# The largest of experts 1 to 7 placed last, with 192 places: 64 of them as plain fp32 products on halves of the TensorE array

## The diff under test

There are now ordinary passes for seven experts (and their overflow passes), and then one last, larger one (`expert(items, True)`), for the expert of 1 to 7 with the most tokens. It takes 192 tokens: 128 as before and 64 more ("side"), which come straight from the unsplit fp32 weights in the ring, in two matmuls of 256 columns per row: one writes partitions 0 to 63, the other 64 to 127. Each works on 64 columns of the array. Overflow passes remain for an expert over 128 tokens (over 192 for the largest). The routing arithmetic on VectorE is longer, the side tokens have their own gather, activation, turn and store, and in the last pass a ring slot is freed by TensorE's last use of it, not by VectorE's split. Expert 0 is always an ordinary pass.

```diff
+SIDE = 64
+SMALL = EXPERTS - 1
+BIG_UP, SIDE_UP, SIDE_Y = 1, 3, 7
 # VectorE: routing
             link(dve.tensor_copy(count, ps[:, MISC, G * EXPERTS:(G + 1) * EXPERTS]))
-            link(TS(is_over, count, float(P), None, ALU.is_gt))
+            link(STT(key8, count, float(EXPERTS), desc0, ALU.mult, ALU.add))
+            link(dve.tensor_reduce(top, key8[:, 1:EXPERTS], X, ALU.max))
+            link(TT(big, key8, top.to_broadcast([P, EXPERTS]), ALU.is_equal))
+            link(TS(cap, big, float(SIDE), float(P), ALU.mult, ALU.add))
+            link(TT(is_over, count, cap, ALU.is_gt))
...
+            TS(items, rank[:, EXPERTS - 1:EXPERTS], float(SMALL), None, ALU.add)
             link(TT(order, is_over, rank, ALU.mult))
...
 # VectorE: a pass
+                        up = BIG_UP if big else b + 1
                             link(STT(sg, th, 1.0, ps[:, b, :], ALU.add, ALU.mult))
-                            STT(hid_tok, sg, 0.5, ps[:, b + 1, :], ALU.mult, ALU.mult).then_inc(act_done, 1)
+                            STT(hid_tok, sg, 0.5, ps[:, up, :], ALU.mult, ALU.mult).then_inc(act_done, 1)
+                            if big:
+                                n = ROW // 2
+                                dve.wait_ge(side_tanh, q + 1)
+                                STT(side_sg, side_th, 1.0, ps[:, SIDE_UP, 0:n], ALU.add, ALU.mult).then_inc(side_chain, 1)
+                                dve.wait_ge(side_chain, q + 1)
+                                STT(side_tok, side_sg, 0.5, ps[:, SIDE_UP, n:2 * n], ALU.mult, ALU.mult
+                                    ).then_inc(side_done, 1)
...
 # SyncE: loads of the last pass
+            big = sp.value_load(plan[0:1, P_BIG:P_BIG + 1], min_val=1, max_val=EXPERTS - 1)
...
+                    sp.wait_ge(stage_used, loads * CUTS + i * (2 * SLOTS) + (ST_MOE + CUTS + 2 * (j - SLOTS + 1)))
+                    expert_stage(None, big * FC + i * SLOTS + j, j)
...
 # TensorE
+            def side(bank, col, tokens_64, w, start, stop):
+
+                n = ROW // 2
+                for h in range(2):
+                    ins = pe.matmul(ps[h * SIDE:(h + 1) * SIDE, bank, col * n:(col + 1) * n], tokens_64, w[:, h * n:(h + 1) * n],
+                                    start=start, stop=stop)
+                return ins
...
+                    raw = ring[:, slot(ST_MOE + r // PER), r % PER * ROW:(r % PER + 1) * ROW]
                     if kind == "down":
...
                         ins = product(ps[:, YB + half, :], hid_hi[:, q % 2, c], hid_lo[:, q % 2, c], w,
                                       (q, k) == (0, 0), (q, k) == (GROUPS - 1, GC - 1))
+                        if big:
+                            if (k, half) == (0, 0):
+                                pe.wait_ge(side_hid_ready, q + 1)
+                            ins = side(SIDE_Y, half, side_hid[:, q % 2, k % 2, k // 2, :], raw, (q, k, half) == (0, 0, 0),
+                                       (q, k, half) == (GROUPS - 1, GC - 1, 1))
                     else:
-                        ins = product(ps[:, 2 * (q % 2) + (kind == "up"), :], hg_hi[:, k, :], hg_lo[:, k, :], w,
-                                      k == 0, k == KD - 1)
+                        up = kind == "up"
+                        if big and up and k == 0 and q >= 1:
+                            pe.wait_ge(side_hid_ready, q)
+                        bank = BIG_UP if big and up else 2 * (q % 2) + up
+                        ins = product(ps[:, bank, :], hg_hi[:, k, :], hg_lo[:, k, :], w, k == 0, k == KD - 1)
+                        if big:
+                            if r == 0:
+                                side_gather()
+                            if not up and k == 0:
+                                if q == 0:
+                                    pe.wait_ge(side_x_ready, 1)
+                                else:
+                                    pe.wait_ge(side_done, q)
+                            ins = side(SIDE_UP, int(up), side_x[:, k, :], raw, k == 0, k == KD - 1)
...
+            with pe.Fori(0, items) as i:
+                expert(i, False)
+            expert(items, True)
```

More of the change, by code:

```diff
@@ L162 @@
 ITEMS = EXPERTS + OVER
-ZEROED = ITEMS + 1 + OVER
+SIDE = 64
+SMALL = EXPERTS - 1
+P_ITEMS, P_EXPERT, P_BIG, P_LOADS, P_ALL = 0, 1, SMALL + OVER, SMALL + OVER + 1, SMALL + OVER + 2
+YG_ZERO = SMALL + 2
+ZEROED = ITEMS + 1 + ITEMS + 2 - YG_ZERO
 def mlstm_conformer_kernel(nc, vecs, consts, rowc, x_in, pos, w_gate, w_router, mix, ff, moe, c0, norm_out,
@@ L204, in mlstm_conformer_kernel @@
         first = ExitStack()
-        plan_f = sb("plan_f", P, 8)
-        plan = ctx.enter_context(nc.sbuf_tensor("plan", [1, 8], mybir.dt.int32))
+        plan_f = sb("plan_f", P, P_ALL)
+        plan = ctx.enter_context(nc.sbuf_tensor("plan", [1, P_ALL], mybir.dt.int32))
         dest = ctx.enter_context(nc.sbuf_tensor("dest", [P, 2 * 2 * G], mybir.dt.uint32))
         xg = nc.dram_tensor("xg", [(ITEMS + 1) * P, D], f32)
-        yg = nc.dram_tensor("yg", [(ITEMS + 1) * P, D], f32)
+        yg = nc.dram_tensor("yg", [(ITEMS + 2) * P, D], f32)
         work = first.enter_context(nc.sbuf_tensor("work", [P, WORK], f32))
@@ L283, in mlstm_conformer_kernel @@
         over = carve(4, EXPERTS)
+        ranks = carve(7, EXPERTS)
+        one_of = carve(4)
+        side_x = carve(KD, SIDE)
+        side_th, side_sg, side_tok = carve(ROW // 2), carve(ROW // 2), carve(ROW // 2)
         assert at[0] <= 2 * HEADS * T
@@ L295, in mlstm_conformer_kernel @@
         has, who = carve(more), carve(more)
+        side_y = xn[:, 0, 0:ROW]
+        side_hid = xn[:, 0, ROW:2 * ROW].rearrange("p (q c h t) -> p q c h t", q=2, c=2, h=2)
         picked = ring[:, 0:2, 0:G * D].rearrange("p j (g n) -> p j g n", g=G)
@@ L369, in mlstm_conformer_kernel @@
         all_stored = sem("all_stored")
+        side_in, side_turned, side_x_ready = sem("side_in"), sem("side_turned"), sem("side_x_ready")
+        side_tanh, side_chain, side_done = sem("side_tanh"), sem("side_chain"), sem("side_done")
+        side_hid_turned, side_hid_ready = sem("side_hid_turned"), sem("side_hid_ready")
+        side_y_ready, side_y_stored = sem("side_y_ready"), sem("side_y_stored")
         xi_in, yg_stored, picked_in = sem("xi_in"), sem("yg_stored"), [sem("picked_in0"), sem("picked_in1")]
@@ L435, in _ @@
                 expert_stage(m, m, m)
-            with sp.Fori(1, (EXPERTS - 1) * FC // SLOTS) as i:
+            with sp.Fori(1, FC // SLOTS) as i:
                 for j in range(SLOTS):
@@ L442, in _ @@
             sp.wait_ge(plan_ready, 1)
-            items = sp.value_load(plan[0:1, 7:8], min_val=1, max_val=1 + OVER)
-            with sp.Fori(0, items) as k:
-                e = sp.value_load(plan[0:1, bass.ds(k + 1, 1)], min_val=0, max_val=EXPERTS - 1)
+            loads = sp.value_load(plan[0:1, P_LOADS:P_LOADS + 1], min_val=SMALL - 1, max_val=SMALL - 1 + OVER)
+            with sp.Fori(0, loads) as k:
+                e = sp.value_load(plan[0:1, bass.ds(k + P_EXPERT, 1)], min_val=0, max_val=EXPERTS - 1)
                 with sp.Fori(0, FC // SLOTS) as i:
                     for j in range(SLOTS):
-                        sp.wait_ge(split_ready, k * CUTS + i * (2 * SLOTS)
-                                   + (FF_CUTS + (EXPERTS - 1) * CUTS + 2 * (j - SLOTS + 1)))
+                        sp.wait_ge(split_ready, k * CUTS + i * (2 * SLOTS) + (FF_CUTS + CUTS + 2 * (j - SLOTS + 1)))
                         expert_stage(None, e * FC + i * SLOTS + j, j)
+            big = sp.value_load(plan[0:1, P_BIG:P_BIG + 1], min_val=1, max_val=EXPERTS - 1)
+            for j in range(SLOTS):
+                sp.wait_ge(split_ready, loads * CUTS + (FF_CUTS + CUTS + 2 * (j - SLOTS + 1)))
+                expert_stage(None, big * FC + j, j)
+            with sp.Fori(1, FC // SLOTS) as i:
+                for j in range(SLOTS):
+                    sp.wait_ge(stage_used, loads * CUTS + i * (2 * SLOTS) + (ST_MOE + CUTS + 2 * (j - SLOTS + 1)))
+                    expert_stage(None, big * FC + i * SLOTS + j, j)
+            rows = sp.snap((loads + 3) * P)
+            sp.wait_ge(side_y_ready, 1)
+            for n in range(2):
+                sp.dma_start(yg[bass.ds(rows, SIDE), :].rearrange("t (h s n) -> t h s n", h=2, s=2)[:, :, n, :],
+                             side_y[n * SIDE:(n + 1) * SIDE, :].rearrange("t (h n) -> t h n", h=2)
+                             ).then_inc(side_y_stored, 16)
         @block.gpsimd
@@ L495, in _ @@
                 elif it < ZEROED:
-                    i = it - OVER
+                    i = it - ITEMS - 1 + YG_ZERO
                     pool.dma_start(yg[i * P:(i + 1) * P, :], zeros).then_inc(xg_zeroed, 16)
@@ L515, in _ @@
             pool.wait_ge(plan_ready, 1)
-            items = pool.value_load(plan[0:1, 0:1], min_val=EXPERTS, max_val=ITEMS)
+            items = pool.value_load(plan[0:1, P_ITEMS:P_ITEMS + 1], min_val=SMALL, max_val=SMALL + OVER)
```

(116 more changed lines are left out.)

## What the kernel has to compute

```python
def swiglu(t, w1, w2):
    u = t @ w1                                  # 1024 -> 2 * 3584
    return (jax.nn.silu(u[..., :D_FF]) * u[..., D_FF:]) @ w2

def moe_ffn(h, w_router, w1, w2):
    ...
    top_v, top_i = lax.top_k(logits, TOP_K)     # 2 of 8
    probs = jax.nn.softmax(top_v, axis=-1)
    combine = jnp.sum(jax.nn.one_hot(top_i, N_EXPERTS) * probs[..., None], axis=1)
    for e in range(N_EXPERTS):
        out = out + combine[:, e:e + 1] * swiglu(t, w1[e], w2[e])
```

## Where the time went without the edit

| what | value |
|---|---|
| time, median of 3 runs (lowest, highest) | 1923.36 us (1920.42, 1925.63) |
| the profiled execution: time, span | 1918.2 us, 1916.5 us |
| granted TensorE clock, mean over the span | 0.97 |
| PE busy | 1802.0 us (94%), 8952 matmuls |
| DVE busy | 1421.6 us (74%) |
| ACT busy | 1068.2 us (56%) |
| DMA | 568.57 MB, mean 297 GB/s |
| chain that ended last | PE 85%, DVE 7%, DMA 3% |

### One profiled run, no edit

The page is one execution under the profiler, slowest core; times in us unless marked ns, Lnnn a source line. Parts: engine busy times, 40 slices in busy tenths (PEclk is TensorE's granted clock), DMA queues, the critical chain, the costliest instruction groups (busy, mean ns, idle before and its releaser), DMA issues.

```text
span 1916.5 us, 24827 instructions
## 1 busy us (share of the span) xinstructions
PE 1802.0 (94%) x8952; PEld 1485.0 (77%) x8952; DVE 1421.6 (74%) x1566; ACT 1068.2 (56%) x1061; POOL 48.1 (3%) x95
## 2 busy tenths in 40 slices
PE   6999999799997999499999999999999999999993
PEld 3778867799996765488888888888888888888883
DVE  1543435556554784499999999999999999999995
ACT  1222224433333122377777777777777777777772
POOL 0001110000000000100000000000000000000001
PEclk9999999899998999599999999999999999999997
DMA  9466678345443556299999999999999999999972
GB/s 394 164 247 232 220 269 316 124 176 196 181 160 110 202 226 235 95 372 373 383 374 383 377 377 375 380 379 381 374 379 376 386 372 381 377 379 378 378 297 88
DMA packets 63002, 568.57 MB, mean 297 GB/s; under 512 B 7268, under 2 KB 7396, under 8 KB 15204
## 3 DMA queue, kind: packets, MB, share of 16 engines
q1 hardware_dynamic: 54144, 539.13, 73.0%
q0 software_dynamic: 5392, 19.41, 2.8%
q10 hardware_dynamic: 3412, 9.28, 1.2%
HBM read 549.43 MB, written 18.36 MB: 296 GB/s over the span
## 4 chain that ended last, share of the span: by engine, by line
PE 85%; DVE 7%; DMA 3%; issue 2%; ACT 2%; POOL 0%; DVEq 0%; POOLq 0%; SPq 0%; ACTq 0%
PE ps L1534 22%; PE ps L1536 22%; PE ps L1535 22%; PE ps L1399 6%; PE ps L1396 3%; DVE work L1168 3%; DMA ring<-mix 2%; PE ps L1321 1%; PE ps L1527 1%; PE ps L1710 1%; PE ps L1624 1%; DVE w_lo L1282 1%; ACT w_hi L838 1%; PE ps L1452 1%; PE ps L1608 1%
## 5 line engine op out<-in xcount | busy, mean ns | idle before, releaser
L1282 DVE TENSOR_TENSOR w_lo<-ring,w_hi 128x1536 fp32r<-128x1536 f32 x504 | 873.7, 1756 | 76.4 <-ACT w_hi L838 76.0
L838 ACT ACTIVATE w_hi<-ring 128x1536 fp32r<-128x1536 f32 x504 | 750.7, 1492 | 232.6 <-PE ps L1536 222.1
L1534 PE MATMUL ps<-w_hi,hg 128*128 128x512 f32 x1072 | 424.8, 396 | 6.7 <-DVE w_lo L1282 4.4
L1535 PE MATMUL ps<-w_lo,hg 128*128 128x512 f32 x1072 | 419.3, 391 | 0.0
L1536 PE MATMUL ps<-w_hi,hg 128*128 128x512 f32 x1008 | 393.6, 390 | 0.0
L1536 PE MATMUL ps<-w_hi,hid 128*128 128x512 f32 x680 | 265.9, 391 | 0.0
L1534 PE MATMUL ps<-w_hi,hid 128*128 128x512 f32 x616 | 241.9, 393 | 3.0 <-DVE hid L1276 3.0
L1535 PE MATMUL ps<-w_lo,hid 128*128 128x512 f32 x616 | 240.1, 390 | 0.0
L1534 PEld LDWEIGHTS ps<-w_hi,hg 128*128 128x128 f32 x1072 | 202.5, 189 | 47.5 <-DVE w_lo L1282 4.8
L1535 PEld LDWEIGHTS ps<-w_lo,hg 128*128 128x128 f32 x1072 | 202.8, 189 | 40.8
L1536 PEld LDWEIGHTS ps<-w_hi,hg 128*128 128x128 f32 x1008 | 189.7, 188 | 40.2
(11 more groups left out here) (234 smaller groups left out, 1674.8 us busy)
## 6 DMA issues: line engine op xcount, KB each, us to landing
ring<-moe SPq DMA_DIRECT2D x252, 1536.0 KB, 8.3
ring<-mix SPq DMA_DIRECT2D x92, 1024.0 KB, 6.8
ring<-ff SPq DMA_DIRECT2D x28, 1536.0 KB, 6.4
xg<-work POOLq DMA_DIRECT2D x12, 512.0 KB, 6.5
so<-xg POOLq DMA_DIRECT2D x10, 512.0 KB, 8.5
yg<-so ACTq DMA_DIRECT2D x10, 512.0 KB, 9.1
work<-c POOLq DMA_DIRECT2D x8, 257.0 KB, 6.9
c_out<-work ACTq DMA_DIRECT2D x8, 257.0 KB, 5.8
```

The lines of the kernel that those rows point to most:

```text
L838: act.activation(w_hi[:, s % W_BUFS, :], ring[:, sl, s % 2 * CUT * ROW:(s % 2 + 1) * CUT * ROW], ACT.Copy).then_inc(hi_ready, 1)
L1282: TT(w_lo[:, s % W_BUFS, :], ring[:, slot(ST_MOE + s // 2), s % 2 * CUT * ROW:(s % 2 + 1) * CUT * ROW], w_hi[:, s % W_BUFS, :].bitcast(f32 ...
L1534: pe.matmul(out, a_hi, b_hi, start=start, stop=False)
L1535: pe.matmul(out, a_hi, b_lo, start=False, stop=False)
```

## A guess before measuring

TensorE was taken to bound the expert part. A last pass of 262 us against 238 for two ordinary ones (24 us more), plus 2 us routing and 2 us store, gave 1951 us, range 1885 to 2040.

## On the chip

Change in run time: +1.6%.

The changed kernel takes 1953.19 us (median of 4, 1952.18 to 1954.05) beside 1924.38 us for the kernel before in the same rounds: a ratio of 1.0155, 95% interval 1.0139 to 1.0171, 28.8 us more. The profiled execution took 1952.86 us, with a span of 1951.1 us.

What follows compares the result with a forecast made beforehand.

Steps and rivals of the forecast that it cites:

- That TensorE bounds the expert part: Expert part: TensorE matmuls cover 119.67 us of a 120 us window; last-pass slack on VectorE and weight stream brings nothing.
- Eight passes, one pass of 118.9 us gone: Expert passes: if the large expert is one of 1 to 7 with at most 192 tokens, nine become eight, saving 118.9 us.
- The other side of that choice: Expert passes: large expert is number 0 or over 192, nine stay, side work of about 143 us is cost, near 2068 us.
- 0.65 us for the side products of a row: Last pass: four side records per weight row, between 0.91 us in line and 0.46 in full overlap, taken as 0.65 us.
- 0.2 us for the change of width: Last pass: each row switches from full array to halves and back, where loads can't be hidden, estimated at 0.2 us.
- The sum: Last pass: 0.71 + 0.65 + 0.2 = 1.56 us per row, 262 us against 238 for two ordinary passes, 24 us more.
- Routing and store: Outside the passes: the longer routing chain adds 2 us and the side store 2 us.
- The strongest way to the other side: Last pass: full overlap, free switches, 1.17 us per row, 197 us, 41 less, about 1885 in all; faster overall had chance 0.30.

## Afterwards

### Why the prediction came out right, and which of its terms did not

The forecast was 1951 us, slower than before; the kernel took 1953.19.

**What decides the outcome.** One pass of 119.3 us was removed, and 64 side tokens were added to the last pass at 1.475 - 0.68 = 0.795 us for each of 168 weight rows, 133.6 us. With 7.2 us of small losses the last pass takes 260.1 us, where the last two of before took 238.6. The cause that tips the balance is the change of the array from full width to halves and back in every row, about 0.35 us each, 59 us over 168 rows. With the same matmuls put together after each three rows, 105 changes fewer, the kernel took 1911.92 us beside 1920.52 before: not 28.8 us slower but 8.6 us faster. The difference of 37.4 us, which the last pass shows alone, has the size of 105 x 0.35 = 37 us.

**That TensorE bounds the expert part, so that slack of the other engines brings nothing.** Right. VectorE and DMA fell to about half their load in the last pass and gave nothing back; with the side matmuls left out that pass became 132.6 us long, so they and their changes of width are 127.5 us of the 260.1.

**Eight passes, one pass of 118.9 us gone.** Right (it measures 119.3): the weight loads went from 252 to 224. This was taken as the likelier case, since the trace of the kernel before shows that one expert is over 128, not which or by how much. The other side of that choice, nine passes and near 2068 us, lay outside the stated range of 1885 to 2040; it did not come to it.

**0.65 us for the side products of a row.** Too much, and from a row that was misread. It was carried over from the modulation products, an earlier stage whose matmuls use four tiles of 32 columns: 32 records in 5.34 us were taken for an overlap of 2.7 in place of 4. But TensorE was granted half its clock in most of that stretch (0.68 on average). The same loop comes again 11 us later in the trace of the kernel before, at full clock:

```profile
706.93 5.34 PE L1321 MATMUL ps<-ring,silu_c 128*32 128x512 f32 x32
...
718.02 3.64 PE L1321 MATMUL ps<-ring,silu_c 128*32 128x512 f32 x32
...
718.47 0.13 PEld L1321 LDWEIGHTS ps<-ring,silu_c 128*32 128x32 f32 x4 [0.30 <-issue]
718.90 0.13 PEld L1321 LDWEIGHTS ps<-ring,silu_c 128*32 128x32 f32 x4 [0.30 <-issue]
```

```profile
core 0: us, PE busy (x) PEld busy (x) DVE busy (x) ACT busy (x) POOL busy (x), PEclk, DMA share, GB/s
708.05:708.90 0.85, 0.85 (x8) 0.21 (x4) 0.78 (x3) 0.85 (x4) 0.00 (x0) 0.50 0.12 48
718.00:721.60 3.60, 3.60 (x34) 0.95 (x33) 3.50 (x11) 0.42 (x1) 0.00 (x0) 1.00 0.92 314
```

A round of four records took 0.85 us at a granted clock of 0.50 (its loads begin at 708.05, the next at 708.90), but 0.43 us at 1.00. That is no more than one such record would take alone, 0.456 us as twice the 0.228 of 256 columns: four tiles overlap in full, and 4 times the mean clock of 0.68 is the 2.7 that was read. So do two halves overlap in full: with both put on the same 64 columns a row of the changed kernel grew by 0.425 us, two records of 0.213, so the products of a row need about 0.43 us.

**0.2 us for the change of width.** Too little: 0.35 us by the kernel with the side products of three rows put together (37.4 us for 105 changes), and 1.475 - 0.68 - 0.43 = 0.37 by the row itself. The estimate came from the 0.64 us between load rounds in the same stretch of half clock, where the array doesn't change its width; at full clock 0.30 stands there. The changed kernel's loads stand still for 0.36 us before the side products and 0.39 after. With the side products over the full width the gaps were gone and a row took 1.56 us, the records in a line and nothing more, so neither the operand type nor a weight load outside the even stream is the cause. The Trainium skill, "TensorEngine Tiling (Array Packing)", section Key Properties, says that a change of tiling mode, other than a change of tile, drains TensorE, and that tiles can load and multiply in parallel; the traces agree with both: 0.35 us for a change there and back, and halves that overlap in full. That the gap is the drain itself is the page's account; the runs show only that it goes with the change of width.

**The sum.** The two errors almost cancel: 0.85 us per row forecast, 0.795 measured. That they do is luck, and so is most of the closeness of the 1951 us. The forecast of 262 us for the pass met 260.1 only because of 7.2 us that it did not have: chiefly 3.12 us in which TensorE waited for the first side activation, about 2.3 us lost on the next two rows at a granted clock of 0.50 (2.63 us a row in place of 1.475), and 1.3 us in the first row, where the side tokens are gathered. No run took this wait away, so its worth is read from the trace alone.

**Routing and store.** The routing chain from the copy of the counts to the destinations went from 2.1 to 4.5 us, 2.4 more, where 2 was forecast. The store was forecast at 2 us more; the end of the kernel grew by 4.0: from the last product to the add by GpSimd that waits for all stores it takes 8.2 us, as against 4.2 before (the last product ends there at 1887.74). The side rows must first be copied out of PSUM and go from the SyncE queue. The add in the kernel before, and the end of the changed kernel:

```profile
1891.94 0.19 POOL L523 TENSOR_TENSOR mean<-half 128x2 f32<-128x2 f32 x1 [130.39 <-DMA yg<-so]
```

```profile
1918.30 0.69 DVE L1372 COPY xn<-ps 128x512 f32<-128x512 f32 x1 [14.42 <-PE ps L1778]
1919.19 1.43 SPq L479 DMA_DIRECT2D yg<-xn  x2
...
1926.51 0.19 POOL L557 TENSOR_TENSOR mean<-half 128x2 f32<-128x2 f32 x1 [275.11 <-DMA yg<-xn]
```

The last pass gives 21.5 us, the routing 2.4 and the end 4.0, together 27.9 of the 28.8 us between the medians. The two profiled spans are 34.6 us apart: 5.5 us of it had already come up before the routing, where the work is the same, and the profiled execution of the kernel before was itself 6 us under its median, so this is put down to single executions. Another 1.1 us lies between the routing and the last pass and wasn't followed up.

**The strongest way to the other side.** It was stated as full overlap of the halves and free changes, 41 us under two passes. The overlap was true. The free changes were not, and three rows to a change were enough to pass the kernel before.

### What to carry to other kernels

Price small matmuls on part of the array by their records and, apart from them, by each change between full and partial width; collect the partial ones so that there are few changes. A rate taken from another loop holds the clock of that stretch, so read the granted clock beside it: here a mean clock of 0.68 was taken for poor overlap. When a whole pass is traded for side work, compare per weight row: here 0.795 us was spent against 119.3 / 168 = 0.71 us saved, and 0.35 of the 0.795 was the change of width, most of which grouping took away.

### What the runs showed of the hardware

- Two products of 64 columns each on different halves of the array overlap in full: four records of 256 columns take about 0.43 us, and 0.85 us when both use the same half.
- Four tiles of 32 columns overlap in full as well: a round of four records of 512 columns takes 0.43 us at full clock, and 0.85 at a granted clock of 0.50.
- Going from the full array to halves and back costs about 0.35 us at full clock, with four side records between as with twelve. Weight loads stop for 0.36 us before and 0.39 us after.
- Switching between fp32r and plain fp32 matmuls at full width cost nothing visible: 1.56 us for a row, 0.68 + 4 x 0.22.
- After 3.12 us of idleness in the expert part, TensorE was granted 0.50 (1.2 GHz) for about 5 us, and a row took 2.63 us in place of 1.475. With the side products grouped it idled for 2.42 us, and 0.50 followed there too, for about 3 us.
